# Identity products in TensorE's waits, and the local products of a state-space scan issued later

## The diff under test

A helper `fill(out, count)` issues `count` products of the 128x128 identity with itself into a piece of PSUM that nothing reads. It is called with 6 and 10 products in the start, with 3 in each of the heads' steps 4 to 9, and with 18 in the first gate chunk of each layer, between the transposes and the wait for their split. And the 64 products inside the slots wait until the low half of the scan has done 46 of its 62 steps.

```diff
--- before.py
+++ after.py
@@ -369,6 +369,13 @@
 
             pe.wait_ge(ident_in, 16)
 
+            def fill(out, count):
+
+                for _ in range(count):
+                    pe.matmul(out, ID[:], ID[:], start=True, stop=True)
+
+            fill(Y[:, 1, 0:P], 6)
+
             def turn_x(g):
                 if g % 2 == 0:
                     pe.wait_ge(x_in[g // 2], 16)
@@ -376,6 +383,7 @@
 
             turn_x(0)
             turn_x(1)
+            fill(Y[:, 1, 0:P], 10)
 
 
             _, per, c0, b0 = PHASES["win"]
@@ -472,6 +480,8 @@
                     scores(s + 1)
                 if s >= 3:
                     values(s - 3)
+                if 4 <= s < HEADS + 2:
+                    fill(TP[:, 0, 0, 0:P], 3)
                 if 1 <= s <= 2 * HEADS:
                     turn_probs(s - 1)
 
@@ -507,6 +517,8 @@
                                 quarter_normed(pe, 8 * layer + j // 2 + 1)
                                 turn(g0 + j, RES[:], 256 * j)
                                 turn(g0 + j + 1, RES[:], 256 * (j + 1))
+                            if j == 0:
+                                fill(Y[:, 1, 0:P], 18)
                             pe.wait_ge(turned, g0 + j + 1)
                         chunk(c0 + per * b + j, 0, None, XH, XL, 2 * j, KT, (b0 + b) % 2)
 
@@ -607,6 +619,7 @@
             pe.wait_ge(e_out_act, 8)
             pe.wait_ge(e_out_dve, 8)
             pe.wait_ge(kk_in, 16 * 16)
+            pe.wait_ge(scan[0], 3 * 46)
 
             def bank_of(pair):
```

## What the kernel has to compute

```
h = x
for i in range(2):
    mix = hybrid_attention(h)  if i == 0  else  s5_glu(h)
    h = LN(ALPHA * h + mix)
    ple = (p[i] @ ple_w[i]) * sigmoid(h @ ple_gate_w[i])
    h = LN(ALPHA * h + (silu(h @ Wg) * (h @ Wu)) @ W_out + ple)
```

## Baseline

| | |
|---|---|
| median of the runs | 2473.98 us |
| the profiled execution | 2473.81 us |
| its span, first to last instruction | 2472.0 us |
| mean granted TensorE clock | 0.971 |
| TensorE busy | 2340.4 us, 95% of the span |
| VectorE busy | 1453.1 us, 59% |
| ScalarE busy | 1033.2 us, 42% |
| DMA | 483.02 MB, 195 GB/s |

### Its profile

The page is one execution under the profiler, slowest core; times in us unless marked ns, Lnnn a source line. Parts: engine busy times, 40 slices in busy tenths (PEclk is TensorE's granted clock), DMA queues, the critical chain, the costliest instruction groups (busy, mean ns, idle before and its releaser), DMA issues.

```text
span 2472.0 us, 32904 instructions
## 1 busy us (share of the span) xinstructions
PE 2340.4 (95%) x10996; PEld 1927.8 (78%) x10996; DVE 1453.1 (59%) x1924; ACT 1033.2 (42%) x1134; POOL 219.3 (9%) x327
## 2 busy tenths in 40 slices
PE   8999999999999999999948499989999999999996
PEld 6888687888888888888836488868888888888885
DVE  5544757666667776557836755475544444445455
ACT  4443544444444334444333044344444443444442
POOL 0000048501111011101210000000000000000000
PEclk9998999999999999999969799999999999999998
DMA  6554264768787667767685156556555555555553
GB/s 237 186 181 128 87 198 144 234 222 259 256 266 251 227 232 240 240 196 253 228 196 171 51 183 195 171 181 196 192 187 189 189 191 194 191 191 189 188 189 117
DMA packets 136992, 483.02 MB, mean 195 GB/s; under 512 B 18656, under 2 KB 19168, under 8 KB 135744
## 3 DMA queue, kind: packets, MB, share of 16 engines
q1 hardware_dynamic: 121568, 429.44, 53.7%
q0 software_dynamic: 14048, 50.80, 6.8%
q10 hardware_dynamic: 1280, 1.48, 0.2%
HBM read 457.80 MB, written 19.14 MB: 193 GB/s over the span
## 4 chain that ended last, share of the span: by engine, by line
PE 91%; DVE 5%; DMA 2%; issue 1%; ACT 1%; DVEq 0%; SPq 0%; ACTq 0%
PE ps L349 28%; PE ps L350 28%; PE ps L351 28%; PE ps L365 1%; PE ps L628 1%; PE ps L589 1%; DMA h_quarter<-res 1%; DVE w_lo L974 1%; DVE gated L1549 1%; DMA raw<-in_w_in 1%; DVE gated L1547 1%; DMA raw<-in_w_glu 1%; DVE res L1202 0%; ACT w_hi L689 0%; PE ps L448 0%
## 5 line engine op out<-in xcount | busy, mean ns | idle before, releaser
L974 DVE TENSOR_TENSOR w_lo<-raw,w_hi 128x1024 fp32r<-128x1024 f32 (+1 forms) x782 | 951.8, 1220 | 859.7 <-ACT w_hi L689 856.7
L689 ACT ACTIVATE w_hi<-raw 128x1024 fp32r<-128x1024 f32 (+1 forms) x782 | 822.1, 1053 | 1190.3 <-PE ps L351 1152.0
L349 PE MATMUL ps<-w_hi,x_hi 128*128 128x512 f32 (+1 forms) x2336 | 917.0, 393 | 17.9 <-DVE x_lo L982 14.8
L351 PE MATMUL ps<-w_hi,x_lo 128*128 128x512 f32 (+1 forms) x2336 | 910.9, 390 | 0.0
L350 PE MATMUL ps<-w_lo,x_hi 128*128 128x512 f32 (+1 forms) x2336 | 910.5, 390 | 0.0
L349 PEld LDWEIGHTS ps<-w_hi,x_hi 128*128 128x128 f32 x2336 | 442.8, 190 | 109.9 <-DVE x_lo L982 16.7
L351 PEld LDWEIGHTS ps<-w_hi,x_lo 128*128 128x128 f32 x2336 | 442.6, 189 | 91.4
L350 PEld LDWEIGHTS ps<-w_lo,x_hi 128*128 128x128 f32 x2336 | 443.0, 190 | 88.4
L349 PE MATMUL ps<-w_hi,hid_hi 128*128 128x512 f32 x704 | 275.2, 391 | 0.0
L350 PE MATMUL ps<-w_lo,hid_hi 128*128 128x512 f32 x704 | 274.1, 389 | 0.0
L351 PE MATMUL ps<-w_hi,hid_lo 128*128 128x512 f32 x704 | 274.0, 389 | 0.0
(11 more groups left out here) (201 smaller groups left out, 1339.7 us busy)
## 6 DMA issues: line engine op xcount, KB each, us to landing
raw<-in_w_inA SPq DMA_DIRECT2D x192, 512.0 KB, 4.3
raw<-in_w_inB SPq DMA_DIRECT2D x160, 512.0 KB, 4.1
raw<-in_w_outA SPq DMA_DIRECT2D x96, 512.0 KB, 4.3
raw<-in_w_outB SPq DMA_DIRECT2D x80, 512.0 KB, 4.3
raw<-in_w_in SPq DMA_DIRECT2D x64, 512.0 KB, 4.1
raw<-in_w_gate SPq DMA_DIRECT2D x64, 512.0 KB, 4.3
raw<-in_w_glu SPq DMA_DIRECT2D x64, 512.0 KB, 4.3
raw<-in_w_out SPq DMA_DIRECT2D x32, 512.0 KB, 4.3
```

The lines of the kernel that those rows point to most:

```text
L349: pe.matmul(o, hi[:, kt + k, cols], WH[:, s, k, 0:width], start=(kt + k == 0), stop=False)
L351: last = pe.matmul(o, lo[:, kt + k, cols], WH[:, s, k, 0:width], start=False, stop=(kt + k == depth - 1))
L689: act.activation(WH[:, s, :, 0:width], RAW[:, s, :, 0:width], ACT.Copy).then_inc(hi_ready, 1)
L974: dve.tensor_tensor(WL[:, s, :, 0:width], RAW[:, s, :, 0:width], WH[:, s, :, 0:width].bitcast(F32), ALU.subtract).then_inc(lo_ready, 1)
```

## Measured

The edit hardly moved the run time (-0.27%).

The changed kernel takes 2468.15 us (median of 18 runs, 2463.56 to 2471.49), beside 2473.99 for the kernel before (18 runs, 2469.99 to 2478.03). The ratio is 0.9973, with a 95% interval of 0.9966 to 0.998. The forecast was 2467.8 us. The profiled execution took 2466.96 us, where the working had given 2467.6.

A forecast was written before the change was run, and what follows sets the result against it. TensorE, with 91% of the chain, was taken as the bound. Gains 2.45 + 2.37 + 1.2 + 0 + 0.2 = 6.2 us turn the profiled 2473.81 into 2467.6, median 2467.8 us; eight-in-ten range 2465.5 to 2471.6.

The forecast's parts named there:

- Gate 0: First layer's first gate chunk: 18 products fill a 3.79 us idle, clock stays up; gain 2.45 us, bounds 0 to 2.55.
- Gate 1: Second layer's first gate chunk: 18 products fit in a 5.07 us idle; gain 2.37 us, bounds 0 to 2.4.
- Heads: Heads' steps 4 to 9, 3 products each: full clock, filled step 3.73 us; gain 1.2 us, best 1.7, loss 2.0.
- Start: Fills of 6 and 10 products: first two chunks speed up, third still waits for its weights at 21.5; gain 0.
- Scan: Toeplitz products moved behind scan step 46: 2.4 to 4.1 us idle remain, read-outs cold again; gain 0.2 us.
- The prize: Most that read-outs at full clock after the scan could gain: 1.7 us.
- A: Rival, chance 0.15: the clock falls in the heads despite their fills, losing 2.0 us there; 2471.0 us.
- B: Rival, chance 0.15: the clock falls in the start while TensorE waits for the third chunk, costing 1.8 us; 2469.6 us.
- C: Rival, chance 0.08: identity products do not keep the clock up, so the kernel slows by 2.7 us to 2476.7 us.
- D: Rival, chance 0.12: clock survives until the read-outs (1.5 us more), heads reach VectorE's bound (0.5); 2465.8 us.

The follow-up runs named there:

- heads only: Kernel before plus only the 3 products in each of the heads' steps 4 to 9: 2473.09 us, ratio 0.9996.
- scan only: Kernel before plus only the wait for scan step 46 ahead of the Toeplitz products: 2473.15 us, ratio 0.9992.
- start only: Kernel before plus only the fills of 6 and 10 products in the start: 2474.59 us, ratio 1.0001.
- more places: Changed kernel without start fills, heads' fills in steps 1 to 6, Toeplitz products behind step 48, fills ahead of second-layer embedding and state-space input: 2462.38 us.
- half the fill: Kernel before plus only the fills in the two gates, with 9 products instead of 18: 2472.27 us, ratio 0.9989.

## Review

### Why the prediction was right, and where it was only nearly so

**Gate 0, 2.45 us: 2.46 in the pair of traces, about 1.7 in general.** Step by step it went as worked out: clock 1.00 through the fill, no slip of the chunk (0.1 was taken), and VectorE's split of the next pair earlier. But the 8.14 us of the earlier trace rows was one execution, in which the clock stayed down for twelve products. In heads only it fell inside the idle too and was down for six. Without a fill, first to second transposes took 12.99 us in the kernel before, 12.05 in heads only, 12.07 in scan only and 12.04 in start only: 12.3 on average. With a fill that does not overrun, it was 10.53, 10.43, 10.72, 10.44 and 10.72: 10.6. So the term was sized by one draw, and too large by some 0.7 us; the prediction's bounds (0 to 2.55) held it. The quarter of a microsecond returned at the third pair was not foreseen, but it too is a matter of the draw: the idle there is 1.04, 1.21, 1.45 and 1.30 us without a fill and 1.30, 1.36, 1.29, 1.36 and 1.29 us with one that doesn't overrun. From the first transposes to the first chunk of the fourth pair the averages are 29.8 and 28.1 us, again 1.7 apart.

**Gate 1, 2.37 us: 2.38.** Here the draws agree: 14.07, 14.03, 14.28 and 14.24 us without a fill, 11.69 to 11.71 with one of 18 or 9 products. The idle of 1.06 us that the working left was there, and the clock held over it.

**Heads, 1.2 us: 1.11 in the pair of traces.** The filled step was predicted at 3.73 us and is 3.74. The unfilled three steps vary: 12.39, 12.40, 14.00, 13.94, 10.89, 12.38 and 12.40 us in seven executions, on average 12.6, so the fills bring 1.35 on average, from a loss of 0.4 to a gain of 2.7. The bounds on record were a gain of 1.7 and a loss of 2.0. The gain of 2.7 lies outside them, because they too were worked out from one unfilled execution (12.39 us).

**Start, 0: no effect that these runs can show.** The DMA that lands for the third chunk hides the faster first two (it started at 22.06 and 22.21 where 21.5 was named), and the wait of 1.75 or 1.64 us behind them did not bring the clock down.

**Scan, 0.2 us: between 0.6 and a loss of 0.3**, against the average of 3.81 us over the seven executions without the move. As the prediction had it, the products end ahead of the scan, an idle of 3.7 us remains (2.4 to 4.1 were named), and the read-outs are cold for a stretch, though in the kernel after the clock fell only behind their start. The Toeplitz products began at 1368.93 us, where the prediction had written 1367. Its own terms give 1369.0: only gate 0 and the heads lie ahead of the scan, and 1372.7 less 2.45 and 1.2 is that. The prize, bounded at 1.7 us, was there: behind step 48, 1.41 us of it was taken (3.58 in the kernel before, 2.17 in more places).

**The sum.** With the averages in place of the one trace it is 1.7 + 2.45 + 1.35 + 0.1 = 5.6 us, beside 5.8 between the medians and 4.9 to 8.4 by the interval. That the forecast of 6.2 came within 0.4 us of the median is partly luck: gate 0 was too large by 0.7 us, heads and gate 1 too small by 0.2 together, and the interval is far wider than what is left. Gates, heads, scan and start measured apart multiply to 0.998 x 0.9996 x 0.9992 x 1.0001 = 0.9969. That agrees with the 0.9973 of the whole, but each factor is uncertain by 0.0009, so it is no sharp test of the sum.

**The rivals.** A: the heads held in both traces with these fills. B: out by start only. C: out by the clock in the fills of gates and heads, of products and of transposes. D (the read-outs run at full clock) did not happen behind step 46 and did behind step 48.

### What to carry to other kernels

Where an engine with a granted clock waits a few microseconds ahead of work on the critical path, filling the wait with work nobody reads can pay, by the difference between that work cold and warm. Size the fill from the trace to end just before the wait does: what overruns costs its full time (0.22 us a product here), and a fill before a further long idle buys nothing. Take the size of such a loss from several executions, since for the same wait both the moment at which the clock falls and how long it stays down differ from one to the next.

### What the runs showed of the hardware

- The same idle in the same place gives different falls of the clock. In gate 0, with 3.8 to 4.1 us of idle and no fill, it fell within the idle in the kernel before and in heads only, and after the chunk had begun in scan only and start only. Over 3.06 us of idle (gate 1, half the fill) it did not fall. Behind 1.71 us (heads, unfilled) it fell in all seven executions, each time after TensorE had started again: the transposes right behind the idle still have a busy time of 0.55 us, the next ones 0.85, as the rows at 279.36 and 284.31, where warm ones have 0.49. The length of an idle alone does not decide it.
- How long the clock stays down differs as well, and with it the price of the same wait: two chunks of gate 0 took 8.14, 6.91, 7.20 and 7.19 us without a fill, where warm ones take 5.6.
- Transposes of the identity, 36 in 4.09 us, held the clock at 1.00 as well as products did.
- An f32 product of two 128x128 identities costs 0.22 us warm, as the product of line 466 does, although nearly all it multiplies is zero.
